# One run of sixteen value matmuls instead of four runs of four, in the attention of an encoder layer

### What does this kernel compute?

```python
def one_block(qblk):
    s = jnp.einsum('bqkgd,bskd->bkgqs', qblk, k, preferred_element_type=jnp.float32) * scale
    p = jax.nn.softmax(s, axis=-1).astype(v.dtype)
    return jnp.einsum('bkgqs,bskd->bqkgd', p, v)
...
mix = jnp.concatenate([pool_out, attn_out], axis=-1) @ w_out
x = x + rms_norm(mix, ln_mix_post)
h = rms_norm(x, ln_ffn_pre)
f = (jax.nn.silu(h @ w_gate) * (h @ w_up)) @ w_down
x = x + rms_norm(f, ln_ffn_post)
```

### Which lines change?

Inside the loop over the steps, `pv(block, j)` issues four of the sixteen matmuls. Before, one such call stood in each of the four steps after a block. Now all four calls stand in the first of the four steps, between the transposes of its two halves, and the other three steps have none. The waits inside `pv`, and the last block of a request, which already ran in one piece behind the loop, are the same.

```diff
@@ -730,8 +730,9 @@
                     if s + 2 < NSTEP:
                         scores(s + 2)
                     turn_p(s, 0)
-                    if s >= 4:
-                        pv(s // 4 - 1, s % 4)
+                    if s >= 4 and s % 4 == 0:
+                        for j in range(4):
+                            pv(s // 4 - 1, j)
                     turn_p(s, 1)
                     if u in (0, 4) and h:
                         turn_o(2 * h - 2 + u // 4)
```

### What does the profiler show before the change?

One profiled execution on the slowest core, in us unless ns is written; L12 is line 12 of the kernel. 1 busy time (PEld: TensorE's weight loads), 2 busy tenths in 40 slices (PEclk: granted clock), 3 DMA queues, 4 the chain that ended last, 5 costly groups with the idle time before them and its releaser, 6 DMA issues.

```text
span 2693.3 us, 35103 instructions
## 1 busy us (share of the span) xinstructions
PE 2567.8 (95%) x12320; PEld 2130.8 (79%) x12320; DVE 1340.8 (50%) x1655; ACT 1128.4 (42%) x1571; POOL 230.0 (9%) x273
## 2 busy tenths in 40 slices
PE   7989999798999989999999999999999999999977
PEld 6868878686887868888888888888888887888856
DVE  6678853667885343233564233564233464333363
ACT  4368844536884443222343332343332344332233
POOL 0034410003441000000000000000000000000000
PEclk9999999899999989999999999999999999999979
DMA  4000034300004462332333423232533232532222
GB/s 136 16 32 17 1 142 119 101 16 32 17 1 143 118 218 94 95 108 86 102 98 129 156 94 95 93 109 96 178 99 104 78 116 70 171 104 95 82 67 70
DMA packets 193589, 249.04 MB, mean 92 GB/s; under 512 B 9392, under 2 KB 154672, under 8 KB 193456
## 3 DMA queue, kind: packets, MB, share of 16 engines
q1 hardware_dynamic: 185968, 220.00, 25.6%
q0 software_dynamic: 7488, 27.27, 2.9%
HBM read 222.08 MB, written 25.17 MB: 92 GB/s over the span
## 4 chain that ended last, share of the span: by engine, by line
PE 79%; issue 10%; POOL 6%; DVE 2%; ACT 1%; DMA 0%; POOLq 0%; SPq 0%; DVEq 0%; ACTq 0%
PE ps L583 76%; PE ps L586 3%; POOL win_s L477 1%; POOL win_s L485 1%; POOL win_s L486 1%; POOL win_s L472 1%; POOL heads L498 1%; POOL wout_a L521 1%; POOL mt_hl L492 0%; POOL qh L508 0%; DVE win L1342 0%; POOL qh L509 0%; POOL mt_hl L491 0%; ACT gated L1227 0%; DMA x<-h_turned 0%
## 5 line engine op out<-in xcount | busy, mean ns | idle before, releaser
L583 PE MATMUL ps<-h2c,wb 128*128 128x512 f32 x4224 | 962.0, 390 | 13.1 <-DVE h2c L1525 10.1
L583 PEld LDWEIGHTS ps<-h2c,wb 128*128 128x128 f32 x4224 | 793.4, 188 | 178.8 <-issue 14.1
L583 PE MATMUL ps<-ff,wb 128*128 128x512 f32 x2112 | 481.8, 389 | 0.0
L583 PEld LDWEIGHTS ps<-ff,wb 128*128 128x128 f32 x2112 | 395.9, 188 | 82.3
L1486 DVE TENSOR_TENSOR wb<-raw_a,wb 128x1024 fp32r<-128x1024 f32 x168 | 198.3, 1222 | 519.1 <-ACT wb L933 519.1
L933 ACT ACTIVATE wb<-raw_a 128x1024 fp32r<-128x1024 f32 x168 | 168.4, 1053 | 303.1 <-PE ps L583 301.5
L1486 DVE TENSOR_TENSOR wb<-raw_b,wb 128x2048 fp32r<-128x2048 f32 x84 | 192.5, 2292 | 140.9 <-ACT wb L933 140.9
L583 PE MATMUL ps<-win,ht 128*128 128x512 f32 (+1 forms) x1152 | 233.5, 361 | 16.7 <-DVE win L1342 16.3
L583 PEld LDWEIGHTS ps<-win,ht 128*128 128x128 f32 x1152 | 189.8, 192 | 48.8 <-DVE win L1342 20.6
L583 PE MATMUL ps<-x,wb 128*128 128x512 f32 x768 | 185.9, 403 | 23.0 <-DVE x L1577 14.7
L933 ACT ACTIVATE ff<-prod 128x512 f32 (+1 forms) x88 | 55.6, 632 | 352.5 <-DVE prod L1495 352.5
(11 more groups left out here) (154 smaller groups left out, 2346.3 us busy)
## 6 DMA issues: line engine op xcount, KB each, us to landing
raw_a<-in_w_gate SPq DMA_DIRECT2D x45, 1024.0 KB, 5.4
raw_b<-in_w_up SPq DMA_DIRECT2D x44, 1024.0 KB, 5.4
raw_a<-in_w_down SPq DMA_DIRECT2D x16, 1024.0 KB, 5.0
raw_b<-in_w_down SPq DMA_DIRECT2D x16, 1024.0 KB, 5.1
raw_a<-in_w_pgate SPq DMA_DIRECT2D x16, 1024.0 KB, 5.1
xs_a<-in_x SPq DMA_DIRECT2D x18, 512.0 KB, 3.5
raw<-in_w_out SPq DMA_DIRECT2D x16, 512.0 KB, 3.7
xs_d<-in_x SPq DMA_DIRECT2D x16, 512.0 KB, 4.9
```

Of the source, the lines that this page charges most:

```text
L583: return nc.tensor.matmul(out, lhs, rhs, start=start, stop=stop)
```

### How long did it take before?

| what | value |
|---|---|
| time, median of 3 runs | 2692.7 us (2691.78 to 2694.07) |
| span of the profiled execution (its own time) | 2693.3 us |
| TensorE (PE) busy | 2567.8 us, 95% |
| VectorE (DVE) busy | 1340.8 us, 50% |
| ScalarE (ACT) busy | 1128.4 us, 42% |
| first and last exponential, first request | 159.2 and 348.7 us |
| first and last exponential in all | 159.2 and 819.8 us |

### Faster or slower?

The edit cost 1.9% of the run time.

| kernel | median | range | ratio to the kernel before, 95% interval |
|---|---|---|---|
| before | 2693.4 us | 2691.8 to 2694.1 (4 runs) | |
| after | 2745.5 us | 2741.9 to 2751.0 (4 runs) | 1.0194, 1.0179 to 1.0208 |

The change makes the kernel 52 us slower. The forecast was 2735 us, with a range of 2713 to 2758.

What follows compares the result with a forecast made beforehand. The prediction took TensorE as the limit of the attention stage, busy for all 25.00 us. Net 1.8 - 0.6 = +1.2 us, taken as about 1.4 us a block, over 30 blocks gave +42 us: 2735 us, range 2713 to 2758.

Steps and rivals of the forecast that it cites:

- the cost of the two steps across the run: Attention stage, exponential to next but one across the sixteen value matmuls: 7.9 us against 6.1 before, +1.8 us a block.
- the pair of steps behind the run: The other two steps of a block: bound by VectorE at 2.6 us a step, about 5.5 us against 6.1.
- hand-overs: Estimated part of the 7.9 us across the value matmuls: about 0.4 us for passing work between engines.
- a sum of 1.2: Net for one attention block of four steps: 1.8 - 0.6 = +1.2 us.
- imperfect overlap: Allowance per attention block that raised the net from 1.2 to about 1.4 us.
- The queue behind the run: In the fourth step, second-half transposes come 3 us late; ScalarE's queue holds the second copy and next exponential behind them.
- The strongest way to the other side: Attention runs of sixteen pipeline better while light steps make up the stall: at most 5 us gained (2688); chance of faster 0.03.

Runs made afterwards that it cites:

- two runs of eight: Changed kernel with eight value matmuls in the first and eight in the third step after a block, instead of sixteen in the first; 2733.9 us, ratio 1.0143.
- ten, two, two and two: Changed kernel with the sixteen value matmuls split as 10, 2, 2 and 2 over the four steps after a block; 2716.8 us, ratio 1.0079.
- one run of eight: Changed kernel with the low-part value matmuls left out, so eight in the first of four steps and none in the others; 2690.5 us in one run.

### Why was the forecast right, and which term was too small?

The direction and the size were forecast: slower, 2735 us with a range up to 2758, against 2745.5 us measured (ratio 1.0194, 1.0179 to 1.0208), so +42 us forecast and +52 us measured. The mechanism was right; the cost of the two steps across the run was too small by 0.5 us a block, and a part of that was made up for by an addition that no row stood behind.

**The main cause.** TensorE sets the pace of the attention stage before the change (busy 25.00 of 25.00 us), and the change adds nothing to its work. It moves twelve of the sixteen value matmuls of a block (four steps of one head and 128 queries) out of steps that could hide more than half of them behind the other engines, into a single step, which hides about as much as each of them could. With only one of the sixteen left in the kernel, a block of four steps took 10.79 us; with all of them spread over the four steps 12.30 us; with all in one run 13.80 us (eight steps in 21.57, 24.60 and 27.60 us, where ScalarE has no weights to copy on the side). So the value matmuls show 1.51 us beyond the pace of the other engines when spread, and 3.01 us when in one piece. The difference, 1.50 us a block, is 45 us over 30 blocks. Between the first and the last exponential of the two requests lie 50 us of the loss. Of the 5 us on top, 2.3 are in the second to fourth head, where ScalarE copies a strip of weights as well (eight steps cost 3.39 us more there instead of 3.00), and about as much is in the last head, whose seven intervals between exponentials cost 4.16 us more.

**The emptied steps are bound by VectorE, and close behind it by ScalarE.** The forecast gave the pair of steps behind the run about 5.5 us, from the row maximum and two subtractions at 2.6 us a step. The trace after has 5.36 and 5.49 us in two blocks, and in three emptied steps of 8.04 us VectorE is busy for 7.78 us and ScalarE for 7.22. With one value matmul of sixteen VectorE was busy for 24.11 of 25.00 us, and a block lost 1.51 us, not the 3.7 us of TensorE's work that had gone (4 x 1.01 less 0.31 us). With the row maximum over half the keys (0.68 us instead of 1.21) the changed kernel took 2723.3 us in a single run, about 28 us over the kernel before instead of 52, with the run where it was: three emptied steps took 7.52 us (295.51 to 303.03 us), and the same three 8.05 us after the change (301.91 to 309.96 us). There ScalarE is busy for 7.38 of the 7.52 us. The maximum was not halved in the kernel before, so this run shows who limits the emptied steps and not what a faster VectorE is worth without the change.

**The full step.** The forecast was 7.9 us from the exponential of one step to that of the next but one, across the run; the trace has 8.57 us in one block (293.34 to 301.91 us) and 8.18 us in the next (307.40 to 315.58 us). This is the term that was too small, by 0.5 us in the mean. The run itself was over-estimated, 4.04 us from four runs of 1.01 us against 3.81 us measured. What the estimate of 0.4 us for hand-overs left out is that TensorE isn't ready for the next scores when the exponential ends. At 308.54 us (307.40 + 1.14) one exponential was done and the scores began at 309.27, 0.73 us later, behind the second half's transposes, which had waited for VectorE, and a turn of queries; in the block with a pooling job, whose three matmuls stand there too, it was 1.23 us.

The four steps of a block add up so, in the mean of the two blocks of a head, from the fifth to the seventh head: the two across the run went from 6.06 to 8.38 us (+2.3, forecast +1.8) and the other two from 6.25 to 5.43 us (-0.8, forecast -0.6). That is 1.50 us against a sum of 1.2. The forecast raised its 1.2 to 1.4 for "imperfect overlap" without a row; that it came so near to 1.50 is in part luck.

**The queue behind the run.** The forecast said that the second half's copy and the next exponential would be held up for 3 us. They are: ScalarE waits 3.11 us and VectorE 3.01 us. But this order is only a part of the cause. With the run moved behind the second half's transposes the kernel still took 2729.0 us against 2695.6 us of the kernel before, +33 us (1.0118, 1.0101 to 1.0135): one exponential then overlaps the matmuls, and ScalarE waits 3.31 us for the next step's transposes. In both places the other engines have no more than one step's work in hand while TensorE is in the run. The Trainium skill, "Trainium Architecture — The Big Picture", section "Inside one NeuronCore", says that each engine has an instruction stream of its own and that only semaphores tie the engines together. The trace agrees: VectorE and ScalarE finish what the first half gave them and then stand 3.01 and 3.11 us until TensorE, behind the run, has made the second.

**How much a step hides.** The step with the run took, from exponential to exponential, the times below. The first of two numbers is for the first block of a head's eight steps, where a pooling job stands just ahead, the second for the second block. The last column sets them against the kernel with one matmul of sixteen, taking that one matmul as hidden whole:

| value matmuls in the step | length of the run | step | more than with one matmul (2.61 and 2.52 us) |
|---|---|---|---|
| 16 | 3.81 us | 5.89 and 5.61 us | 3.28 and 3.09 us |
| 10 | 2.42 us | 4.62 and 4.56 us | 2.01 and 2.04 us |
| 8 | 1.95 us | 4.03 and 3.76 us | 1.42 and 1.24 us |

In this step some 0.4 to 0.7 us of a run are hidden, whatever its length, and what is beyond shows one to one: eight matmuls fewer in the run took 1.86 us from the run and 1.86 us from a block (27.60 to 23.89 us in eight steps). Elsewhere it can be less: with a second run of eight two steps later, that later step took 4.11 and 4.12 us, 1.58 and 1.71 us more than with one matmul, so 0.2 to 0.4 us of 1.95 were hidden; why less, isn't shown. The other three steps of a block give back only 1.1 us (9.12 to 8.05 us in the mean), and nearly all of that comes from the first two matmuls taken out of each: the same three steps took 8.19 us with two value matmuls each, and without any 8.05 us after the change and 8.23 us with the single matmul. So room for about half a microsecond in every emptied step stays unused. That is why shorter runs cost as well: two runs of eight cost 38 us (1.0143, 1.0126 to 1.0160), and ten, two, two and two cost 23 us (1.0079, 1.0059 to 1.0099), roughly 4 to 5 us for each matmul that leaves its own step, over 30 blocks. Counting through the queues had given 10 us or less for two runs of eight, and a fixed 0.63 us hidden in each step had given 8 us for ten, two, two and two; both were too low.

**The strongest way to the other side** was that a run of sixteen pipelines better. It does, by 4.04 - 3.81 = 0.23 us a block, 7 us over 30 blocks, which is part of the net above and far from making up for it. The forecast had bounded this way at 5 us by TensorE's idle time, but what a run saves by being shorter doesn't come out of idle time, so that bound didn't cover it.

**Outside the attention.** The profiled spans differ by 6.2 us outside the stretches from first to last exponential. Half of it lies right behind the first of them. Both kernels have the last block's sixteen matmuls in one piece there. In the kernel before:

```profile
355.13 3.99 PE L583 MATMUL ps<-pt,values 128*128 128x512 f32 x16
...
359.89 0.66 PE L586 MATMUL ps<-ident,ot 128*128 128x128 f32 x4 [0.77 <-ACT ot L933]
```

And in the kernel after:

```profile
381.21 5.90 PE L583 MATMUL ps<-pt,values 128*128 128x512 f32 x16
...
387.88 0.66 PE L586 MATMUL ps<-ident,ot 128*128 128x128 f32 x4 [0.77 <-ACT ot L934]
```

From the last exponential to the transposes behind this run it is 11.21 us before (from 348.68) and 14.23 us after (from 373.65). In the kernel after the granted clock was 1.00 from 369 to 374 us, 0.80 from 374 to 376 and 0.50 from 376 to 385, the lower of its two levels, 1.2 GHz; in the kernel before it stayed at 1.00 in the 8 us behind the last exponential. After the second request it was 1.00 in both, and the same run took 3.99 us in both.

**What stays open.** Why the clock fell there isn't shown: in the kernel after TensorE had stood idle for 1.86 us just ahead in both requests, and the clock fell in one. In the 8 us behind the last exponential the kernel with one run of eight had 0.60 as well, the one with half of the row maximum 0.79, and the ones with the run behind the second half, with two runs of eight and with ten, two, two and two had 1.00. The remaining 3 us have no cause from these runs. Whether deeper buffers of scores or transposes would let TensorE run on was not tried, since all eight PSUM banks are in use.

### What carries over to other kernels?

Where the busiest engine is only some 14% ahead of the next (12.30 us a block against 10.79), spread its movable work over the steps; room in a step can't be saved up when the others hold one step's work only. To price a lump, measure the pace of the other engines with that work left out, and count all of the lump beyond one step's room as added time. Moving the lump behind what the other engines wait for helps (33 us instead of 52 here), but doesn't replace spreading.

### What did the runs show of the hardware?

Four value matmuls of 512 columns take 1.01 us to the start of the next work of TensorE and sixteen take 3.81 us, at full clock: 2.80 / 12 = 0.233 us for each further one. The Trainium skill, "TensorE: Matmul & The Clock Gate", section "Wait — 56ns, not 53.3ns?", has 215.7 ns from start to start of warm matmuls with N = 512. The trace has 8% more for these float32r matmuls, each with a weight load of its own, and the trace decides here; no run shows which of the two the difference is due to. TensorE's idle time inside the stage (23.25 of 25.00 us busy) left the granted clock at 1.00. Behind the first request's stage it fell to 0.50 in the kernel after, and sixteen value matmuls, 3.99 us long at 1.00, took 5.90 us there, a part of them at 0.50.
